# Two scratch banks instead of three for the small TensorE tasks of a hybrid decoder layer

## The edit

SCRATCH goes from 3 to 2. Behind a chunk of w_in later than K's first group, at most two small tasks run (BETWEEN); the others queue. When the next chunk is one for all tokens, queued tasks run inside it, one behind the hi products of each bank (INSIDE), ahead of its w_lo products; in front of an own chunk they go on waiting for the next boundary. The order of the tasks is as in AFTER. The first transpose of the queries (qT 0) moves from behind chunk 13 to behind chunk 14; qT 1 stays behind chunk 21. Only TensorE's placing changes: ScalarE and VectorE go through AFTER as before.

```diff
--- before.py
+++ after.py
@@ -161,7 +161,7 @@
 
 put_after(end_of("K", 0) - 1, ("column_sums",), ("row_sums",))
 for _g in range(NG):
-    put_after(end_of("Qa", _g) + 4 + 2 * _g, ("qT", _g))
+    put_after(end_of("Qa", _g) + 5 + _g, ("qT", _g))
 for _g in range(NG):
     put_after(end_of("Qr", _g) + 1, ("qrT", _g))
 
@@ -201,7 +201,20 @@
 TASK_AT = {name: n for n, name in enumerate(TASKS)}
 BANKS = 4
 WARM = 27, 9
-SCRATCH = 3
+SCRATCH = 2
+
+
+AT_ONCE = 2
+INSIDE, BETWEEN = {}, {}
+_queue = []
+for _c in range(C_END):
+    if _queue and _c in WINDOW:
+        for _b in range(BANKS):
+            if _queue:
+                INSIDE[_c, _b] = _queue.pop(0)
+    _queue += AFTER.get(_c, [])
+    _n = AT_ONCE if _c + 1 < C_OUT and _c > end_of("K", 0) else len(_queue)
+    BETWEEN[_c], _queue = _queue[:_n], _queue[_n:]
 
 
 USES = []
@@ -785,6 +798,8 @@
                 else:
                     pe.wait_ge(hi_ready, c + 1)
                 for b in range(BANKS):
+                    if ks[0] == 0 and (c, b - 1) in INSIDE:
+                        small(*INSIDE[c, b - 1])
                     if free and free[b][1]:
 
                         pe.wait_ge(*free[b])
@@ -794,6 +809,8 @@
                             pe.wait_ge(flag("hT_lo_ready"), kc * CK + k + 1)
                         product(b, k, hT_hi, w_h, kc == 0 and k == 0, False)
                         product(b, k, hT_lo, w_h, False, False)
+            if (c, BANKS - 1) in INSIDE:
+                small(*INSIDE[c, BANKS - 1])
             pe.wait_ge(lo_ready, c + 1)
             for b in range(BANKS):
                 for k in range(CK):
@@ -859,7 +876,7 @@
             banks = large(c, banks)
             if c == min(AFTER):
                 pe.wait_ge(flag("const_in"), 16)
-            for name in AFTER.get(c, ()):
+            for name in BETWEEN[c]:
                 small(*name)
 
     def whole(eng, name, g, b=0):
```

## The program it belongs to

```python
z = rms_norm(x, norm_mix) @ w_in
q_a, k_a, v_a, q_r, f_r, i_r, g_r = jnp.split(z, splits, axis=-1)
q_a = rotary(rms_norm(q_a, q_gain), pos); k_a = rotary(rms_norm(k_a, k_gain), pos)
o_att = rms_norm(attend(q_a, k_a, v_a, lam), att_gain) * (1.0 - lam_init)   # softmax1 - lam * softmax2
o_rnn, rnn_state = hgrn2_recurrence(q_r, k_r, i_r, log_f, rnn_state0)
o_rnn = rms_norm(o_rnn, rnn_gain) * silu(g_r)
x = x + concatenate([o_att, o_rnn]) @ w_out
ffn, conv_buf = conv_ffn(rms_norm(x, norm_ffn), conv_buf0, w_gate, w_up, conv_w, conv_b, w_down)
x = x + ffn
x = x + sigmoid(rms_norm(x, norm_ple) @ w_ple_gate) * (p @ w_ple_proj)
```

## The kernel as it stood

| what | value |
|---|---|
| three runs | 1000.45, 1003.37 (median), 1006.82 us |
| profiled execution | 1005.9 us, span of its slowest core 1004.0 us |
| spans of the 8 cores | 995.4 to 1004.0 us |
| TensorE matmuls busy | 982.1 us (98%) |
| VectorE, ScalarE busy | 675.3 us (67%), 607.7 us (61%) |
| chain that ended last | TensorE 69%, DMA 22%, VectorE 4%, ScalarE 3% |
| granted TensorE clock | 0.999 to 1.000 on every core |
| DMA | 247 GB/s mean, 339 GB/s between 540 and 600 us |

### Its profile

The page is one execution under the profiler, slowest core; times in us unless marked ns, Lnnn a source line. Parts: engine busy times, 40 slices in busy tenths (PEclk is TensorE's granted clock), DMA queues, the critical chain, the costliest instruction groups (busy, mean ns, idle before and its releaser), DMA issues.

```text
span 1004.0 us, 11367 instructions; the slowest of 8 cores (995.4 to 1004.0 us)
## 1 busy us (share of the span) xinstructions
PE 982.1 (98%) x4608; PEld 660.9 (66%) x4608; DVE 675.3 (67%) x604; ACT 607.7 (61%) x574; POOL 172.2 (17%) x143
## 2 busy tenths in 40 slices
PE   9999999999999999999999999999999999999987
PEld 8777777777777777778766566666666554444544
DVE  3847275586344663424269899989888777777777
ACT  4664474563414644142567887778787766566675
POOL 0100504100000000000100266654333320000000
PEclk9999999999999999999999999999999999999999
DMA  9736545534242343578589999999999999999993
GB/s 243 249 126 203 194 163 176 179 135 168 105 148 94 126 151 121 189 229 281 183 235 342 340 338 334 338 339 336 338 332 337 336 339 334 340 339 335 340 328 119
DMA packets 37547, 247.93 MB, mean 247 GB/s; under 512 B 5254, under 2 KB 5539, under 8 KB 9140
## 3 DMA queue, kind: packets, MB, share of 16 engines
q1 hardware_dynamic: 33784, 238.08, 70.9%
q0 software_dynamic: 3712, 9.14, 2.9%
HBM read 244.44 MB, written 2.81 MB: 246 GB/s over the span
## 4 chain that ended last, share of the span: by engine, by line
PE 69%; DMA 22%; DVE 4%; ACT 3%; issue 1%; SPq 1%; ACTq 0%
PE product L778 24%; PE product L768 10%; PE product L761 10%; PE product L762 10%; PE product L779 9%; DMA w_raw_window<-in_w_down 7%; DMA w_raw_window<-in_w_up 3%; DMA w_raw<-in_w_down 3%; DMA w_raw_decay<-in_w_ple_gate 3%; DMA fb<-in_w_ple_gate 3%; ACT w_hi L905 2%; DVE w_lo L1237 2%; DMA w_raw<-in_w_in 2%; PE scratch L591 2%; PE scratch L627 1%
## 5 line engine op out<-in xcount | busy, mean ns | idle before, releaser
L1237 DVE TENSOR_TENSOR w_lo<-w_raw,w_hi 128x2048 fp32r<-128x2048 f32 x92 | 210.7, 2294 | 175.2 <-ACT w_hi L905 174.9
L905 ACT ACTIVATE w_hi<-w_raw 128x2048 fp32r<-128x2048 f32 (+2 forms) x96 | 175.7, 1833 | 137.1 <-PE product L778 61.3
L1237 DVE TENSOR_TENSOR w_lo<-w_raw_window,w_hi 128x2048 fp32r<-128x2048 f32 (+1 forms) x74 | 171.4, 2329 | 31.8 <-ACT w_hi L905 31.5
L905 ACT ACTIVATE w_hi<-w_raw_window 128x2048 fp32r<-128x2048 f32 (+1 forms) x74 | 139.6, 1892 | 46.1 <-DMA w_raw_window<-in_w_down 24.8
L761 PE MATMUL product<-w_hi,h2T_hi 128*68 128x512 f32 x416 | 164.8, 396 | 2.6 <-ACT w_hi L905 2.5
L762 PE MATMUL product<-w_hi,h2T_lo 128*68 128x512 f32 x416 | 164.0, 394 | 0.0
L778 PE MATMUL product<-w_hi,hT_hi 128*128 128x512 f32 x384 | 153.6, 400 | 1.6 <-ACT w_hi L905 1.3
L778 PE MATMUL product<-w_hi,hT_lo 128*128 128x512 f32 x384 | 151.2, 394 | 0.0
L768 PE MATMUL product<-w_lo,h2T_hi 128*68 128x512 f32 x416 | 113.8, 395 | 1.6 <-DVE w_lo L1237 1.4
L778 PE MATMUL product<-w_lo,hT_hi 128*128 128x512 f32 x384 | 93.2, 395 | 0.0
L778 PEld LDWEIGHTS product<-w_hi,hT_hi 128*128 128x128 f32 x384 | 72.2, 188 | 25.5 <-issue 6.9
(11 more groups left out here) (270 smaller groups left out, 1350.0 us busy)
## 6 DMA issues: line engine op xcount, KB each, us to landing
w_raw<-in_w_in SPq DMA_DIRECT2D x52, 1024.0 KB, 5.6
w_raw_window<-in_w_down SPq DMA_DIRECT2D x21, 1024.0 KB, 34.2
w_raw_window<-in_w_gate SPq DMA_DIRECT2D x20, 1024.0 KB, 21.0
w_raw_window<-in_w_up SPq DMA_DIRECT2D x19, 1024.0 KB, 22.1
w_raw<-in_w_gate SPq DMA_DIRECT2D x11, 1024.0 KB, 20.9
w_raw<-in_w_up SPq DMA_DIRECT2D x10, 1024.0 KB, 20.9
w_raw<-in_w_down SPq DMA_DIRECT2D x9, 1024.0 KB, 35.0
w_raw_window<-in_w_out SPq DMA_DIRECT2D x6, 1024.0 KB, 9.2
```

The costliest lines, as they stand in the source:

```text
L905: return nc.scalar.activation(out, in_, f, **kw)
L1237: dve.tensor_tensor(flat(lo, c)[:, h:], flat(raw(c), c)[:, h:], flat(hi, c)[:, h:].bitcast(F32), ALU.subtract).then_inc(lo_ready, 1)
```

## On the chip

The edit cost 1.2% of the run time.

The changed kernel takes 1014.25 us (median of 4 runs, 1013.03 to 1015.36) against 1003.16 us before (4 runs, 1000.45 to 1006.82). The ratio is 1.012, with a 95% interval of 1.0101 to 1.0139: it became slower by 11.1 us, and the forecast range of 1001 to 1009.5 us does not hold it.

What follows compares the result with a forecast made beforehand. The prediction took TensorE, almost always busy where the change acts, to set the pace. 1003.4 + 3.2 (interruptions) + 0.5 (bank waits) - 1 (better spread) is about 1006 us; it predicted 1005.5, range 1001 to 1009.5.

Steps and rivals of the forecast that it cites:

- The change removes no matmul: On TensorE: the change takes away no matmul; 19 small tasks by count only move into chunks for all tokens.
- TensorE sets the pace and passes a delay on: TensorE is busy 100.00 of 100 us between 210 and 310 us; stages up to 540 us pass their delay on.
- Nineteen interruptions at 0.17 us, 3.2 us: Small tasks inside chunks for all tokens: each interrupts the products once more, 0.17 us each, 3.2 us on TensorE's path.
- Waits for banks, 0.5 us: Two scratch banks instead of three seldom make TensorE wait: a few collisions, 0 to 2 us in all, taken as 0.5.
- The gain of 1 us: Better spread of the small tasks: next to nothing to win back from TensorE's waits, credited with 1 us.

## Review

### Why the prediction was wrong

The forecast was 1005.5 us (1001 to 1009.5), no change by over 1%; measured were 1014.25 us against 1003.16, 1.2% slower.

**The main cause.** Each head has two score matmuls that each use one half of the 128 partitions (0 to 63 and 64 to 127). Next to each other they ran at the same time, 1.01 us for both; the change puts products between the two of all eight heads, and each then takes 1.0 us by itself. The busy time of the scores went from 9.3 to 17.2 us with the same 32 records of 616 to 617 ns. With two banks and everything else of the change, but the two scores kept together, the stage of w_in took 9.45 us less (439.89 and not 449.34 us). With the kernel before and nothing but four transposes put between the two scores of seven heads, it took 7.23 us more than before.

**"The change removes no matmul", so the work stays the same: this step failed.** It took unchanged instructions for unchanged time, and put the parting of neighbours at nothing. Where two scores overlap, their order is part of their price. The chain before the change had it: four score records (two for each of two matmuls) in 1.01 us, at a mean of 617 ns each. The page of the Trainium skill "TensorE: Matmul & The Clock Gate", Part 3 on packing small matmuls, says that small matmuls on different tiles of the array run concurrently, and draws it for different row groups; this case's trace agrees, with 1.01 us for two and 1.00 us for one. No run put both scores on the same half, so that it takes opposite halves is not shown here.

**TensorE sets the pace and passes a delay on: right in the main.** 12.81 us are lost in the stage of w_in, and 11.1 us arrive at the end; a part comes back later, where transfers of weights already filled the DMA engines. Where the clock granted fell to 0.81 after 540 us, nothing came back: with four transposes between the scores 7.23 us lost in the stage ended as 8.3 us, and with the scores kept together 3.36 us ended as 3.3.

**Nineteen interruptions at 0.17 us, 3.2 us: too much.** With the pairs kept and three banks, 16 interruptions cost next to nothing: of the 1.51 us over the kernel before, 1.02 come from the later first transpose of the queries and 0.47 from another pair that was parted, small scores that took 0.38 us together and take 0.35 us for each half (four transposes beside the second half take 0.15 us more). At least 0.10 of the 0.17 us was the first product's slow start behind a score (0.33 us to the next product and not 0.23), which the boundary had already paid. What does cost is a gap of its own around a lone score. The first chunk with one inside has it: the last product before it starts at 178.60 and would let the next start at 178.83, the score starts at 178.93; the product behind it keeps the next one waiting for 0.33 us (179.93 to 180.26) and not 0.23. That is 0.2 us beside the 1.0 us, and the chunk took 12.44 us where it had taken 11.23. The page of the Trainium skill "TensorEngine Tiling (Array Packing)", Key Properties, says that a change of tiling mode drains TensorE; these two gaps of 0.1 us agree with it, though no run parted the mode from the rest.

**Waits for banks, 0.5 us: too small, and not the main issue.** Two banks cost 1.85 us when the scores stay together, and 1.0 when they are parted. The largest single wait of a small task was 1.2 us for a copy of the transposed keys, at the boundary to which the first transpose of the queries was moved, one short own chunk behind two tasks that transpose keys. Most of it is not saved by a third bank, since the next tasks need the moved transpose: with three banks they waited 0.8 us for it. And with two banks and the scores together, one second score started 0.72 us after the first, so that its pair took 1.73 us.

**The gain of 1 us: not seen.** TensorE's idle time before the change was near nothing in this stage, and no run went under the kernel before.

### What to carry to other kernels

Matmuls that overlap share one price, and their neighbourhood in the program is part of it: treat such a pair as one task when tasks are moved. Before a change such a pair can be found by the busy time for each record, against a group of like shape:

```profile
L627 PE MATMUL scratch<-kT,qT 64*68 64x512 f32 x32 | 9.3, 617 | 0.0
...
L591 PE MATMUL scratch<-const,score 68*128 68x68 f32 x40 | 4.2, 228 | 0.0
...
L696 PE MATMUL scratch<-tok,more_const 128*128 128x512 f32 x8 | 3.8, 593 | 0.0
```

The scores are busy for 0.29 us a record, and the f32 matmuls of full height with as many columns for 0.48. That count times mean is over twice the busy time is not enough: it holds for the transposes too (40 x 0.228 = 9.1 us in 4.2), and there is no such pair among them. Where a schedule is thinned out to save a buffer, count what is parted, not only what is moved.

### What the runs showed of the hardware

- Two f32 matmuls of 64 rows and 512 columns on opposite halves of the partitions take 1.01 us together and 1.00 us alone. Four transposes between them (0.39 us in head 1, 206.93 to 207.32) are enough to lose the whole overlap. What parting costs is 1.13 to 1.15 us for a pair that had overlapped in full.
- A full-height f32 task inside a chunk is nearly free of extra cost. The two that spread the samples' values (128 x 512) moved from behind chunk 34 into chunk 35, and chunks 34 and 35 with their tasks took 20.20 us after and 20.14 us before.
- In the stage of w_in the trace repeats closely: before the change the eight cores took 436.47 to 436.58 us for it, and at chunk 13, before any difference in placing, the profiled cores of all six traces are within 0.09 us of each other, counted from chunk 4. A small fall of the granted clock shows at once: in the experiments cores 6 and 7 were granted 0.94 to 0.98 over parts of the stage and took 1.6 to 3.7 us more than cores 0, 1, 4 and 5 of the same execution.
